# A ring of ten weight tiles, a cap of five transfers in flight, and a halved last tile in a streaming transformer layer

## The edit

- The ring has ten slots of 1 MB in place of eight. The memory comes from sharing: `spare` (1 MB) and the own tiles of `uT` and `x_own` are gone. `x1` and `hid` lie in `x[:, 0, :]`, `uT` in `keys`, and `x_own` in the third part of `wide`, where the gate biases were.
- `x_own`, a copy between two places of SBUF, is therefore made later: with the first load of `g_c` in place of the tenth of the first pair. ScalarE and VectorE wait for it before the mixing of `y_b` writes over `x`.
- The squares of ScalarE, of which only the sums are used, are written to `gA` or to the start of `s`.
- From the sixth load on, SyncE also waits until the transfer five loads back has landed.
- The last weight tile is laid out in memory so that each of its two transfers brings half of the output columns for both of its row blocks. TensorE finishes the left 256 columns when the first half is there, then the right ones. To this end all four `down` streams put their left and right 256 columns into two banks of the accumulator, with two matmuls of 256 columns in place of each one of 512. The last sum and the store go in halves as well.

```diff
-    RING = 8
+    RING = 10
+    AHEAD = 5
...
-        spare = sb("spare", [P, D])
...
-        uT = sb("uT", [P, MH, 2, 2 + CHUNK])
...
-        x_own = sb("x_own", [P, HALF])
...
-        bias_rows = wide[:, 2, :]
+        uT = keys[:, :, :].rearrange("p b d -> p (b d)")[:, 0:MH * 2 * (2 + CHUNK)] \
+            .rearrange("p (m h c) -> p m h c", m=MH, h=2)
+        bias_rows = x_own = wide[:, 2, :]
...
-        x1, hid = spare[:, 0:HALF], spare[:, HALF:D]
-        squares = hid
+        x1, hid = (x[:, 0, i * HALF:(i + 1) * HALF] for i in range(2))
+        squares_of = [gA, gA, gA, scratch[:, 0:HALF]]
...
             def copy_own_x():
+                sp.wait_ge(*full_of("bias_c", 1))
...
             for n, at in enumerate(LOADS):
                 if n >= RING:
                     wait_for_slot(n)
+                if n >= AHEAD:
+                    sp.wait_ge(*arrived(*LOADS[n - AHEAD]))
...
                     sp.dma_start(slot[:, 0:HALF], rows[:, 0:HALF]).then_inc(full, 16)
+                    sp.wait_ge(*arrived(*LOADS[n - AHEAD + 1]))
                     sp.dma_start(slot[:, HALF:D], rows[:, HALF:D]).then_inc(last_full, 16)
...
                     load_gate_biases()
+                elif at == ("solo", "g_c", 0):
                     copy_own_x()
...
-            sp.wait_ge(result_done, 1)
-            sp.dma_start(t["out"], result).then_inc(stored, 16)
-            sp.wait_ge(stored, 16)
+            for c in range(2):
+                cols = slice(c * N // 2, (c + 1) * N // 2)
+                sp.wait_ge(result_done, c + 1)
+                sp.dma_start(t["out"][:, cols], result[:, cols]).then_inc(stored, 16)
+            sp.wait_ge(stored, 32)
...
+            def down_step(acc, stationary, moving, first):
+
+                for c in range(2):
+                    for h in range(2):
+                        col = (h * 2 + c) * (N // 2)
+                        done = nc.tensor.matmul(acc[h * CHUNK:(h + 1) * CHUNK, c * N:c * N + N // 2], stationary,
+                                                moving[:, col:col + N // 2], start=first, stop=False)
+                return done
...
+            def last_tile():
+
+                name, W = SOLO[-1], N // 2
+                k, f = KT // 2 - 1, int(name[-1])
+                rows = raw[:, slot_of("solo", name, k), :].rearrange("p (c k h n) -> p c k h n", c=2, k=2, h=2)
+                for c in range(2):
+                    pe.wait_ge(*(arrived("solo", name, k) if c == 0 else (last_full, 16)))
+                    for j in range(2):
+                        for h in range(2):
+                            done = nc.tensor.matmul(acc_of[name][h * CHUNK:(h + 1) * CHUNK, c * N:c * N + W],
+                                                    hidT[f % 2][:, TURNED[2 * k + j], :], rows[:, c, j, h, :],
+                                                    start=False, stop=(j == 1))
+                    done.then_inc(own_done, 1)
...
+                    if name == SOLO[-1] and k == KT - 2:
+                        break
...
-                        done = own_step(acc_of[name], hidT[f % 2][:, TURNED[k], :], moving, f == 0 and first,
-                                        f == QUARTERS - 1 and last, cols=1)
+                        done = down_step(acc_of[name], hidT[f % 2][:, TURNED[k], :], moving, f == 0 and first)
...
             gate("g_a", gA)
             exponentials("a")
+            act.wait_ge(x_own_in, 32)
...
             row_reciprocals("a")
+            dve.wait_ge(x_own_in, 32)
...
-            dve.wait_ge(*stream_done(SOLO[-1]))
-            nc.vector.tensor_tensor(result, acc_of[SOLO[-1]][:, 0:N], x1_mine, ADD).then_inc(result_done, 1)
+            for c in range(2):
+                cols = slice(c * N // 2, (c + 1) * N // 2)
+                finished, count = stream_done(SOLO[-1])
+                dve.wait_ge(finished, count + c)
+                nc.vector.tensor_tensor(result[:, cols], acc_of[SOLO[-1]][:, c * N:c * N + N // 2], x1_mine[:, cols], ADD) \
+                    .then_inc(result_done, 1)
```

More of the change, by code:

```diff
@@ L353, in _, with own_step @@
                     load_rel()
-            sp.wait_ge(result_done, 1)
-            sp.dma_start(t["out"], result).then_inc(stored, 16)
-            sp.wait_ge(stored, 16)
+            for c in range(2):
[3 more added lines that the diff above has]
+            sp.wait_ge(stored, 32)
         @block.tensor
         def _(pe):
-            def own_step(acc, stationary, moving, first, last, cols=2):
-                for c in range(cols):
+            def own_step(acc, stationary, moving, first, last):
+                for c in range(2):
                     for h in range(2):
                         done = nc.tensor.matmul(acc[h * CHUNK:(h + 1) * CHUNK, c * N:(c + 1) * N], stationary,
-                                                moving[:, (h * cols + c) * N:(h * cols + c + 1) * N],
+                                                moving[:, (h * 2 + c) * N:(h * 2 + c + 1) * N],
                                                 start=first, stop=last)
+                return done
[5 more added lines that the diff above has]
+                                                moving[:, col:col + N // 2], start=first, stop=False)
                 return done
@@ L631, in stream @@
                             pe.wait_ge(*arrived("solo", name, k // 2))
-                        elif name == SOLO[-1] and k == KT - 1:
-                            pe.wait_ge(last_full, 16)
                         moving = raw[:, slot_of("solo", name, k // 2), (k % 2) * HALF:(k % 2 + 1) * HALF]
@@ L691, in _ @@
                 stream(name)
+            last_tile()
         @block.scalar
@@ L751, in key_squares @@
                         j = b * MH + m
-                        done = nc.scalar.activation(squares[:, m * HD:(m + 1) * HD],
+                        done = nc.scalar.activation(squares_of[i][:, m * HD:(m + 1) * HD],
                                                     keys[:, b, m * HD:(m + 1) * HD], ACT.Square,
@@ L761, in query_squares @@
                 for m in range(MH):
-                    done = nc.scalar.activation(squares[:, m * HD:(m + 1) * HD], q[:, m * HD:(m + 1) * HD],
+                    done = nc.scalar.activation(squares_of[i][:, m * HD:(m + 1) * HD], q[:, m * HD:(m + 1) * HD],
                                                 ACT.Square, accum_out=ss_q[:, m:m + 1])
@@ L864, in _ @@
                         elif k in (3, 5):
+                            if i == 3:
+                                act.wait_ge(ssq_done, 2)
                             bias_out("b" if i == 1 else "a", k // 2 - 1, gB if i == 1 else gA)
@@ L1232, in _ @@
             values_a(1)
-            dve.wait_ge(x_own_in, 32)
             dve.wait_ge(*stream_done("o1"))
@@ L1399 @@
             weights[part][j * P:(j + 1) * P] = weight_tile(load, w_in, w_gate, w_o, w_mlp1, w2_part)
+        last = weights[part][-P:]
+        last[:] = last.reshape(P, 4, 2, d // 8).swapaxes(1, 2).reshape(P, d)
     norm_gains = np.concatenate([norm1_g, norm2_g]).reshape(2 * d // P, P).T
```

## What the kernel has to compute

```python
h  = rms(x)
qa, ka, va, qb, kb, vb, bg, cg, xc = split(h @ w_in)      # w_in: 2048 x 18432
out_a = chunked_relpos_attention(rms(qa), rms(ka), va, rel_bias)
out_b = rms(differential_attention(rms(qb), rms(kb), vb))
out_c = bg * causal_conv3(cg * xc)
g_a, g_b, g_c = split(sigmoid(h @ w_gate + b_gate))
x  = x + (g_a * out_a + g_b * out_b + g_c * out_c) @ w_o
h2 = rms(x)
x  = x + square(relu(h2 @ w_mlp1)) @ w_mlp2               # 8192 hidden columns
```

## Baseline

| | |
|---|---|
| median of 3 runs | 982.09 us (981.17 to 982.21) |
| span of the profiled execution, slowest core (its own device time is not in the record) | 978.5 us |
| spans of the 8 cores | 974.4 to 978.5 us |
| TensorE busy | 853.7 us (87%) |
| VectorE, ScalarE busy | 157.7, 199.6 us |
| weight queue q1 | 322.99 MB, 97.8% of 16 engines |
| rate over the span | 331 GB/s |
| chain that ended last | PE 59%, DMA 39%, ACT 1% |

### Its profile

One profiled execution on the slowest core, in us unless ns is written; L12 is line 12 of the kernel. 1 busy time (PEld: TensorE's weight loads), 2 busy tenths in 40 slices (PEclk: granted clock), 3 DMA queues, 4 the chain that ended last, 5 costly groups with the idle time before them and its releaser, 6 DMA issues.

```text
span 978.5 us, 11088 instructions; the slowest of 8 cores (974.4 to 978.5 us)
## 1 busy us (share of the span) xinstructions
PE 853.7 (87%) x4300; PEld 412.6 (42%) x4300; DVE 157.7 (16%) x216; ACT 199.6 (20%) x444; POOL 33.2 (3%) x21
## 2 busy tenths in 40 slices
PE   3999999999999999999999999978778777666665
PEld 1655566334655665234465567562222221121121
DVE  2232322103323222121112111101000000000000
ACT  2241643413416433412121101100000000000000
POOL 0000100200000100100040000000000000000000
PEclk9999999999999999999999999998888888999999
DMA  8999999999999999899999999999999999999996
GB/s 280 339 321 338 344 343 331 338 340 347 328 342 337 341 334 324 254 321 331 343 334 339 332 344 339 327 341 342 341 341 342 338 341 337 343 338 339 340 339 219
DMA packets 45007, 323.70 MB, mean 331 GB/s; under 512 B 5014, under 2 KB 5142, under 8 KB 5916
## 3 DMA queue, kind: packets, MB, share of 16 engines
q1 hardware_dynamic: 44956, 322.99, 97.8%
HBM read 322.18 MB, written 0.26 MB: 330 GB/s over the span
## 4 chain that ended last, share of the span: by engine, by line
PE 59%; DMA 39%; ACT 1%; issue 1%; DVE 0%; SPq 0%; ACTq 0%; DVEq 0%
DMA raw<-weights_dram 38%; PE acc_own L364 20%; PE acc_win L364 6%; PE acc_win L389 6%; PE acc_win L390 5%; PE acc_win L391 5%; PE acc_win L493 3%; PE acc_win L378 3%; PE side L477 2%; PE side L478 2%; PE side L479 2%; PE side L402 2%; DMA x<-xw_dram 1%; PE side L451 1%; PE side L504 1%
## 5 line engine op out<-in xcount | busy, mean ns | idle before, releaser
L364 PE MATMUL acc_own<-raw,own_h 128*64 128x512 f32 x896 | 210.0, 604 | 6.8 <-DMA raw<-weights_dram 5.2
L364 PE MATMUL acc_win<-raw,kT 128*64 128x512 f32 x512 | 136.6, 655 | 54.6 <-DMA raw<-weights_dram 54.1
L958 DVE TENSOR_TENSOR w_lo<-raw,w_hi 128x1024 fp32r<-128x1024 f32 x64 | 78.0, 1225 | 209.3 <-ACT w_hi L702 195.6
L364 PEld LDWEIGHTS acc_own<-raw,own_h 128*64 128x64 f32 x896 | 59.9, 137 | 122.5 <-issue 121.3
L702 ACT ACTIVATE w_hi<-raw 128x1024 fp32r<-128x1024 f32 x64 | 67.0, 1057 | 179.3 <-PE acc_win L391 122.4
L389 PE MATMUL acc_win<-w_hi,hT_hi 128*128 128x512 f32 x256 | 103.4, 404 | 0.0
L390 PE MATMUL acc_win<-w_hi,hT_lo 128*128 128x512 f32 x256 | 100.0, 391 | 0.0
L364 PEld LDWEIGHTS acc_win<-raw,kT 128*64 128x64 f32 x512 | 38.0, 144 | 147.0 <-issue 147.0
L391 PE MATMUL acc_win<-w_lo,hT_hi 128*128 128x512 f32 x256 | 99.8, 390 | 0.0
L364 PE MATMUL acc_own<-raw,kT 128*64 128x512 f32 x256 | 68.3, 654 | 31.1 <-DMA raw<-weights_dram 30.9
L364 PE MATMUL acc_win<-raw,own_h 128*64 128x512 f32 x256 | 61.8, 625 | 4.9 <-DMA raw<-weights_dram 3.0
(11 more groups left out here) (136 smaller groups left out, 499.6 us busy)
## 6 DMA issues: line engine op xcount, KB each, us to landing
raw<-weights_dram SPq DMA_DIRECT2D x303, 1024.0 KB, 20.0
x<-xw_dram SPq DMA_DIRECT2D x2, 1024.0 KB, 8.7
raw<-weights_dram SPq DMA_DIRECT2D x2, 512.0 KB, 20.0
wide<-rel_near_dram SPq DMA_DIRECT2D x1, 768.0 KB, 18.2
x_own<-x SPq DMA_DIRECT2D x2, 256.0 KB, 20.0
consts<-consts_dram SPq DMA_DIRECT2D x1, 384.0 KB, 25.5
out_dram<-kT SPq DMA_DIRECT2D x1, 256.0 KB, 2.7
first<-first_dram SPq DMA_DIRECT2D x1, 113.0 KB, 2.6
```

The lines of the kernel that those rows point to most:

```text
L364: done = nc.tensor.matmul(acc[h * CHUNK:(h + 1) * CHUNK, c * N:(c + 1) * N], stationary, moving[:, (h * cols + c) * N:(h * cols + c + 1) * N],
L958: nc.vector.tensor_tensor(w_lo[:, n % SPLIT, :], raw[:, slot_of("keys", i, k // 2), (k % 2) * HALF:(k % 2 + 1) * HALF], w_hi[:, n % SPLIT, ...
```

## On the chip

Change in run time: -0.84%.

| | before | after |
|---|---|---|
| median, 4 runs each on one chip | 981.63 us (980.77 to 982.21) | 974.0 us (971.93 to 974.36) |
| profiled execution, device time | not in the record | 973.95 us |
| spans of its 8 cores | 974.4 to 978.5 us, mean 976.6 | 967.8 to 971.9 us, mean 970.4 |
| TensorE busy, slowest core | 853.7 us | 856.2 us |
| weight queue q1, share of 16 engines | 97.8% | 98.2% |

The ratio is 0.9916, with an interval of 0.9902 to 0.993: 7.6 us less by the medians, 6.9 to 9.6 us by the interval.

What follows compares the result with a forecast made beforehand. The prediction took the weight transfers to bound the kernel. From 982.1 us it took 5.8 us for two more ring slots and 0.6 us for the halved last tile, giving 975.7 us, with a range of 972.5 to 980.5 us.

Steps and rivals of the forecast that it cites:

- The term for the slots: x_c stage, 384 to 440 us: two more ring slots let transfers run on for two more tiles, gaining 5.8 us.
- the one for the tail: End of the kernel: halving the last tile gains 0.6 us, 0.3 us from the sum and 0.3 us for the rest.
- the cap: Weight queue: at most five transfers in flight should cost nothing, since about 4.5 were in flight ahead of the x_c stage.
- What bounds the kernel: Whole span: weight transfers bound it, so the end moves only by their lost time or what stands behind the last.
- Why the gain reached the end: Behind the x_c stage: the transfers bound the end again, so the 5.8 us gain should reach it whole.
- its strongest rival: 20 to 960 us: the five-transfer limit idles fast engines by 1%, losing 9.4 us, for 985.1 us; no separate chance given.
- The half of the sum: Last sum, 0.69 us before: halving the last tile leaves only half behind the last transfer, gaining 0.3 us.
- The store: After the last sum: no term of its own, only part of the 0.3 us counted for the rest.
- The uneven end of the engines: Drain, 960 to 971 us: a share of 0.78, taken as a sign that waiting for whole transfers could idle fast engines.

## Afterwards

### Why the prediction was right, and which of its terms were off

The prediction was 975.7 us, 6.4 us faster, and the kernel took 974.0 us, 7.6 us faster than the 981.63 us beside it. The direction and the main mechanism were right. The term for the slots was a little too large (5.8 us, measured 5.2 to 5.6 us), the one for the tail too small (0.6 us, measured 1.0 us), and the cap, put at nothing, may be worth 1 to 2 us.

**What bounds the kernel: right.** The prediction said that the weight transfers set the end, as the share of the 16 DMA engines is 1.00 almost throughout, and that only idle time of these engines can be won. The bytes (322.99 MB) and the rate outside the x_c stage (338 to 342 GB/s) are about the same before and after, and the end came earlier by the idle time that went away. The Trainium skill's page "HBM Reference", section "Specifications (TRN2)", gives about 358 GB/s as a core's share when both cores of a memory domain stream; the trace stays some 5% below that, at 340 GB/s, in every kernel of this study.

**The main cause: two more slots carry the transfers over the x_c stage.** In that stage, the multiplication by the tiles of x_c from 384 to 440 us, TensorE needs longer for a tile than a transfer takes, so the ring is full and SyncE waits for a slot. Before, the engines' share fell to 0.90 over 384 to 440 us in the mean of the eight cores, 5.6 us of idle time; after, it is 1.00 in the mean. By bytes it is 5.4 us: 294 GB/s before, 327 GB/s after, 339 GB/s elsewhere. The prediction took 5.8 us for it, out of the 6.2 us of two transfers. At the end the trace gives 5.2 us: in the mean of the cores TensorE starts on the last two tiles at 964.0 us in place of 969.2 us. That the two slots remove this idle time, and not the cap or the sharing of memory, was shown by putting eight slots back with all else as changed: the share fell back to 0.90, and the cores ended 4.3 us later than with ten slots on the same chip (971.35 against 967.05 us, medians over the cores that ran undisturbed). With nine slots the share was between, 0.94.

**Why the gain reached the end.** The prediction said that behind the x_c stage the transfers bound the end again, so nothing is given back. The share is 1.00 in both kernels from 440 us to the drain. TensorE, which had hardly any slack from 440 to 600 us, did not have to be faster there: core 3 waits for no tile between 540 and 625 us in either kernel. The tiles that the ring held more were used up behind that, where TensorE outruns the transfers. From 650 to 800 us it is busy for 115.6 us of 150 before, at a granted clock of 0.82, and for 101.3 us after, at 0.97, and the transfers bound both alike.

**The cap costs nothing: right, and it may even pay.** The prediction named as its strongest rival that waiting for a whole earlier transfer leaves fast DMA engines idle by 1%, for 985.1 us. Here the cap is the wait that holds the queue to five transfers in flight. With it the share at 650 to 800 us is 1.00 and the rate 340 GB/s, with landings of 15.5 us, so five in flight; before it was 22.4 us, so seven. With ten slots and the cap taken out, landings take 28.6 us, the rate is 339 GB/s, and the cores end 6.05 and 7.25 us below the kernel before (two chips), where the changed kernel is 7.4 us below it (on the first of these). On that chip the slowest undisturbed core of an execution was 968.2 us with the cap and 970.4 us without it, a difference near the scatter. The uneven end of the engines, a share of 0.78 in the last 11 us of transfers, on which the rival rested, was there in both kernels (0.80 after) and is no sign of a cost of the cap. It is not fixed either: with eight slots and the cap the engines were idle for 6.0 to 6.2 us from 940 us to the end, where it was 8.8 us before and 8.1 us after.

**The step that missed is the term for the tail, 0.6 us.** It measured 1.0 us. The half of the sum was right (0.3 us: 0.69 to 0.42 us on VectorE), and so was the reading that TensorE's time on the last two tiles would not shrink, as the last tile is there by the time it is through with the one ahead of it (3.67 us before, 1.95 + 1.74 us after). The store was sized too small, at 0.3 us with all else. Only its second half stands behind the last sum. A half lands in 1.7 to 2.3 us, where the whole store took 2.0 to 3.0 us: 1.8 against 2.5 us in the mean, 0.7 us less. The Trainium skill's page "DMA: Bandwidth & Descriptors", section "Anatomy of one DMA — SWDGE (gpsimd) path", puts setup and completion at about 2 us whatever the size. This case's stores are issued by SyncE, not on that path, and their landing agrees only in part: 1.8 us for a half is already below that figure, and halving the bytes took off 0.7 us of 2.5 us.

**What stays open.** 5.2 us and 1.0 us are 6.2 us of the mean span, and 6.6 us of the slowest core's in the two profiled executions. The medians differ by 7.6 us, with an interval that begins at 6.9 us. So the two terms of the prediction, as measured, leave up to 1.4 us that it had no term for. The first candidate is the cap, by the 1 to 2 us by which it may pay. With eight slots and all else as changed the cores were 1.5 and 3.1 us below the kernel before. The tail explains 1.0 us of it, and the traces put the rest at the end too, where the engines were idle for 2.7 us less than before. That leaves little for the later copy of `x_own` or the sharing of memory, but neither was isolated.

### What to carry to other kernels

In a kernel bound by transfers, look along the span for windows in which the share of the DMA engines falls below 1.00: idle time there is what more buffers can win. A further buffer lets the transfers run on for one more transfer, until the stage's idle time is used up, and if the transfers bound everything behind the stage, nearly all of it reaches the end: 5.2 us of 5.6 us here. Count the idle time at the end as well, since a change that wins in one stage can lose some of it there. How many transfers are in flight is another number than how many buffers there are: five in flight kept the engines as busy as nine. And a chain of waits that turns from the compute engine to DMA after a change may only show a new wait in the issuing queue; the shares of the windows tell whether the bottleneck moved.

### What the runs showed of the hardware

- The rate of 1 MB transfers hardly depended on how many were in flight, from five (landing 15.5 us) over seven (22.4 us) to nine (28.6 us): 338 to 342 GB/s on every core from 650 to 800 us. Only the landing time grew.
- The 16 DMA engines end unevenly, with a share of about 0.8 in the last 11 us of transfers (0.78 before, 0.80 with ten slots and five transfers in flight). How unevenly depends on what went before: from 940 us to the end they were idle for 8.8 us before, 8.1 us as changed, and 6.0 to 6.2 us with eight slots and five in flight.
- At a share of 1.00 the rate still differed between stages: 327 GB/s over 384 to 440 us in the mean of the cores of the changed kernel, 339 GB/s elsewhere.
- A store of 256 KB from SBUF landed in 2.0 to 3.0 us, one of 128 KB in 1.7 to 2.3 us (median of two on each core), in the eight cores of one execution each.
